# Third pair of a seven-product down projection: its last three products among the next up panels

## The chip, the cores and the metric

The kernel runs on one core of a Trainium2 chip. The metric is the device time of one execution in microseconds (us). Each product of two fp32 matrices is made from fp32r halves: a "high" copy and a "low" remainder of each operand, and three matmuls (high by high, low by high, high by low).

## The reference, cut to what matters

One decoder layer over 512 tokens of width 1024: a token-mixing part with attention and a recurrence, a squared-ReLU MLP of inner width 4096, and a gated embedding. The change touches only the MLP:

```python
h = h + _rmsnorm(mix, g_post_mix[l])
hn = _rmsnorm(h, g_pre_mlp[l])
u = jnp.square(jax.nn.relu(hn @ w_up[l]))
h = h + _rmsnorm(u @ w_down[l], g_post_mlp[l])
gate = jax.nn.sigmoid(_rmsnorm(h, g_ple[l]) @ w_ple_gate[l])
```

## The kernel before, in words

The inner width of 4096 is cut into eight **eighths** of 512. Each eighth has two up panels and two down panels of 128x2048 in `wst`. Six eighths are taken in three pairs, `PAIRED = 3`, and the last two (`LATE = 2`) one by one.

A **pair** q computes eight up tiles of 128x512 (f = 0 to 7, four panels u0 to u3, two tiles each, `up_products`, L2020). The down projection of a pair is a 2x2 block product made with seven block products instead of eight. They are numbered 1 to 7 and run in `ORDER = (3, 6, 2, 1, 5, 4, 7)` by `seventh` (L2036), 24 matmuls each. Products 3, 6, 2 and 1 of a pair come right behind its up panels. Products 5, 4 and 7 of the pairs 0 and 1 stand between the up panels of the next pair. The third pair has no next pair, so its 5, 4 and 7 stand alone, one behind the other.

Each weight block goes through a two-deep buffer `Whi`/`Wlo`: ScalarE writes the high copy (`use_high`, L732, activation at L737), VectorE the remainder (`use_low`, L1113, at L1116). The table `uses` gives the order, and a block may be converted when the use two places ahead of it is over on TensorE. Products 4 and 7 need a sum of weight blocks first, which VectorE makes (`weight_sum`, L1119, at L1131: the fourth and the fifth sum of a pair). The left operands lie in a ring of five slots in `Uhi`/`Ulo` (`left_high`, `left_low`). A product goes to two PSUM banks, `QB[4]` and `QB[5]` or `QB[6]` and `QB[7]` in turn, and VectorE adds them to `ACC` (`accumulate`, L1156, two adds at L1165). `QB` is `PB[4:] + PB[:4]`, so `QB[4]` is called bank0 in the lists of the order.

The two **late eighths** follow: four up tiles, then the down projection in two halves nh of 512 columns, 48 matmuls each. Of the first late eighth the up tiles go to `QB[0..3]`, half nh=0 of the down projection to `QB[4..7]`, half nh=1 to `QB[0..3]`. ScalarE writes the relu into a buffer `relu`, its square into `usq`, and the high copy into `Uhi`. Its panels are converted by `hi` (L725, at L729) and `lo` (L1103, at L1107). Before the down result is added to `Y`, VectorE must join the seven accumulators with eight adds (`combine` at L1551, the last at L1584, which counts `dn_ev` to 1). TensorE waits for that count ahead of the first down product.

Each engine runs its instructions in the order in which the code gives them. SyncE issues the DMAs in its own order: `load_slot` for pairs, `load_panel` for single panels.

Of the kernel before, what the change touches and what calls it, by code (L numbers as in the profile page):

```python
# [16 lines left out]
P = 128  # L17
SEQ, DM, DFF, PLE = 512, 1024, 4096, 256
# [18 lines left out]
EIGHTHS, PAIRED, LATE = 8, 3, 2  # L37
SKIP = 8 * PAIRED
# [66 lines left out]
def build(nc, xn, wst, gpre, gvec, gpost, pos, w2, ctab, lmask, eye, out):  # L105
# [3 lines left out]
    with ctx:  # L109
# [93 lines left out]
        relu = view(aU, 1024).rearrange("p (a n) -> p a n", a=2)  # L203
        usq = view(aU + 1024, 1024).rearrange("p (a n) -> p a n", a=2)
        gain1 = view(aU + 2048, 1024)
# [134 lines left out]
        up_mm = sem("up_mm")  # L340
        up_relu = sem("up_relu")
        up_sq = sem("up_sq")
# [108 lines left out]
        def last_use(g):  # L451
# [10 lines left out]
            if g < G_GATE:  # L462
                e, c = (g - G_MLP) // 4, (g - G_MLP) % 4
                return (up_mm, 4 * e + 2 * c + 2) if c < 2 else (dn_mm, 8 * e + 4 * (c - 2) + 4)
# [61 lines left out]
        uses += [(PAIRED - 1, i) for i in (5, 4, 7)]  # L526
# [10 lines left out]
        for q in range(PAIRED):  # L537
            for name in ("u0", "u1", "u2", "u3", "b12", "b22", "b11", "b21"):
# [55 lines left out]
        def _(sp):  # L594
# [41 lines left out]
            for q in range(PAIRED):  # L636
# [22 lines left out]
                if q < PAIRED - 1:  # L659
                    load_slot(q + 1, "u0")  # L660
                else:
                    sp.dma_start(raw[:, G_MLP % 2, :], wst[G_MLP + SKIP]).then_inc(raw_in[G_MLP % 2], 16)
                split_of(q, 1)
                if q < PAIRED - 1:
                    load_slot(q + 1, "u1")
                else:
                    sp.dma_start(raw[:, (G_MLP + 1) % 2, :],
                                 wst[G_MLP + 1 + SKIP]).then_inc(raw_in[(G_MLP + 1) % 2], 16)
            sp.wait_ge(op_lo, 14 * PAIRED)
# [47 lines left out]
        def _(act):  # L717
# [252 lines left out]
            def gate_hi(c):  # L970

                g = G_GATE + c
                act.wait_ge(raw_in[g % 2], 16 * (g // 2 + 1))
                act.wait_ge(*((up_mm, 4 * LATE) if c < 2 else last_use(g - 2)))
                nc.scalar.activation(gate_w(Xhi, c), raw[:, g % 2, :], ACT.Copy).then_inc(hi_done, 1)
# [21 lines left out]
            for q in range(PAIRED):  # L997
# [41 lines left out]
                use_high(*((q + 1, "u0") if q < PAIRED - 1 else (q, 5)))  # L1039
                left_high(q, 5, 1)  # L1040
                left_high(q, 4, 0)
            q = PAIRED - 1
            use_high(q, 4)
            left_high(q, 4, 1)
            left_high(q, 7, 0)
            use_high(q, 7)
            left_high(q, 7, 1)
            act.wait_ge(m_mm, 7 * PAIRED - 1)
            hi(G_MLP, 16 * (G_MLP // 2 + 1))
            act.wait_ge(m_mm, 7 * PAIRED)  # L1050
            hi(G_MLP + 1, 16 * ((G_MLP + 1) // 2 + 1))

            for e in range(LATE):
                for c in range(4):
                    if c < 2:
                        for f in range(2 * c, 2 * c + 2):
                            u = 4 * e + f
                            act.wait_ge(up_mm, u + 1)
                            nc.scalar.activation(relu[:, f % 2, :], QB[(0 if e == 0 else 4) + f][:, :],
                                                 ACT.Relu).then_inc(up_relu, 1)  # L1060
                            act.wait_ge(up_relu, u + 1)
                            if u >= 2:
                                act.wait_ge(up_lo, u - 1)
                            nc.scalar.activation(usq[:, f % 2, :], relu[:, f % 2, :], ACT.Square).then_inc(up_sq, 1)
                            act.wait_ge(up_sq, u + 1)
                            nc.scalar.activation(Uhi[:, f, :], usq[:, f % 2, :], ACT.Copy).then_inc(up_hi, 1)
                    if e == 1 and c >= 2:
                        continue
                    hi(G_MLP + 2 + 4 * e + c)
# [27 lines left out]
        def _(dve):  # L1097
# [388 lines left out]
            for q in range(PAIRED):  # L1486
# [46 lines left out]
                use_low(*((q + 1, "u0") if q < PAIRED - 1 else (q, 5)))  # L1533
                left_low(q, 5, 1)
                left_low(q, 4, 0)
            q = PAIRED - 1
            weight_sum(q, "S", "T", "S", ALU.subtract, ("b21",), 4)
            accumulate(q, 1)
            use_low(q, 4)
            left_low(q, 4, 1)  # L1540
            left_low(q, 7, 0)
            weight_sum(q, "T", "T", "Q", ALU.add, (), 5)
            accumulate(q, 5)
            use_low(q, 7)
            left_low(q, 7, 1)
            accumulate(q, 4)
            lo(G_MLP)
# [5 lines left out]
            accumulate(q, 7)  # L1553
# [5 lines left out]
            combine(3, 5, ALU.add)  # L1559

            for e in range(LATE):
                for c in range(4):
                    if c < 2:
                        for f in range(2 * c, 2 * c + 2):
                            u = 4 * e + f
                            dve.wait_ge(up_hi, u + 1)
                            dve.wait_ge(up_sq, u + 1)
                            V2.tensor_tensor(Ulo[:, f, :], usq[:, f % 2, :], Uhi[:, f, :].bitcast(fp32),
                                             ALU.subtract).then_inc(up_lo, 1)
# [683 lines left out]
```

## Time and profile before

| What | us |
|---|---|
| median of 3 runs | 734.73 |
| lowest and highest | 733.27, 735.40 |
| profiled execution | 735.45 |
| its span, first to last instruction | 733.7 |
| TensorE busy (PE) | 707.8 |
| VectorE busy (DVE) | 451.9 |
| ScalarE busy (ACT) | 366.0 |

The span of the trace is 1.75 us shorter than the time of the same execution. The mean granted TensorE clock is 0.990. A matmul of 128x512 takes about 0.39 us in the trace, and one starts 0.227 us behind the other when nothing is waited for, so that they overlap; what counts is the distance from start to start.

### The profile page before, as it was taken

The page shows a single profiled execution, that of the slowest core. Times are in us where ns is not written, and L with a number is a line of the kernel's source. Part 1 is how long each engine was busy: PE and PEld are TensorE (multiplying, and loading weights), DVE is VectorE, ACT ScalarE, POOL GpSimd, SP SyncE. Part 2 cuts the span into 40 slices and gives each one's busy share as a digit, 9 for nine tenths or more (in the row PEclk, how much of TensorE's full clock was granted, in tenths as well). Part 3 has the DMA queues.
Part 4 walks back from the last instruction along what each step waited for, and adds up shares of the span by engine and source line. Part 5 has one row for each costly group of instructions (what it writes and reads, how often), then busy time and mean ns, then how long its engine had stood idle before and what let it go on. Part 6 is the DMA issues. An engine that isn't in the chain of part 4 may idle for free. (4 is left out here: it accounts for less than half of the span.)

```text
span 733.7 us, 10218 instructions
## 1 busy us (share of the span) xinstructions
PE 707.8 (96%) x4182; PEld 568.6 (78%) x4182; DVE 451.9 (62%) x645; ACT 366.0 (50%) x565; POOL 20.8 (3%) x22
## 2 busy tenths in 40 slices
PE   6999999999999989999999999999999799999898
PEld 5889888888655547887887888878887688888687
DVE  3587773356766563256369748694669956429644
ACT  6674553656556554347545444543545333254741
POOL 2000000000002020003000000000000000000000
PEclk9999999999999997999999999999999999999999
DMA  9605333330211002731213251134113033223102
GB/s 351 226 21 192 115 116 116 115 115 1 87 58 45 15 11 105 272 158 53 73 47 116 85 201 58 58 115 173 58 58 115 24 120 115 77 96 114 59 14 101
DMA packets 13838, 74.31 MB, mean 101 GB/s; under 512 B 1824, under 2 KB 3904, under 8 KB 6112
## 3 DMA queue, kind: packets, MB, share of 16 engines
q1 hardware_dynamic: 13392, 70.56, 26.8%
q0 software_dynamic: 256, 3.11, 1.1%
q8 instruction: 33, 0.54, 0.3%
q14 instruction: 13, 0.11, 0.0%
q10 hardware_dynamic: 144, 0.00, 0.0%
HBM read 70.51 MB, written 2.10 MB: 99 GB/s over the span
## 5 line engine op out<-in xcount | busy, mean ns | idle before, releaser
L1639 PE MATMUL bank<-Xhi,Whi 128*128 128x512 f32 (+1 forms) x480 | 187.3, 390 | 2.2 <-DVE Wlo L1452 1.0
L1641 PE MATMUL bank<-Xhi,Wlo 128*128 128x512 f32 (+1 forms) x480 | 185.4, 386 | 0.0
L1640 PE MATMUL bank<-Xlo,Whi 128*128 128x512 f32 (+1 forms) x480 | 185.3, 386 | 0.0
L1639 PE MATMUL bank<-Whi,Uhi 128*128 128x512 f32 (+1 forms) x304 | 118.3, 389 | 4.1 <-DVE Wlo L1116 3.9
L1640 PE MATMUL bank<-Wlo,Uhi 128*128 128x512 f32 (+1 forms) x304 | 115.7, 381 | 0.0
L1641 PE MATMUL bank<-Whi,Ulo 128*128 128x512 f32 (+1 forms) x304 | 115.6, 380 | 0.0
L1639 PEld LDWEIGHTS bank<-Xhi,Whi 128*128 128x128 f32 x480 | 90.2, 188 | 26.3 <-issue 6.9
L1641 PEld LDWEIGHTS bank<-Xhi,Wlo 128*128 128x128 f32 x480 | 90.2, 188 | 18.3
L1640 PEld LDWEIGHTS bank<-Xlo,Whi 128*128 128x128 f32 x480 | 90.2, 188 | 17.1
L1107 DVE TENSOR_TENSOR Wlo<-raw,Whi 128x2048 fp32r<-128x2048 f32 x28 | 64.1, 2290 | 51.5 <-ACT Whi L729 51.5
L729 ACT ACTIVATE Whi<-raw 128x2048 fp32r<-128x2048 f32 x30 | 57.4, 1913 | 43.9 <-PE bank L1641 35.2
L1116 DVE TENSOR_TENSOR Wlo<-arena,Whi 128x2048 fp32r<-128x2048 f32 x20 | 45.8, 2290 | 45.4 <-ACT Whi L737 45.4
L1639 PEld LDWEIGHTS bank<-Whi,Uhi 128*128 128x128 f32 (+1 forms) x304 | 57.4, 189 | 19.6 <-DVE Wlo L1116 7.5
L737 ACT ACTIVATE Whi<-arena 128x2048 fp32r<-128x2048 f32 x20 | 38.4, 1919 | 55.8 <-PE bank L1641 45.0
L1641 PEld LDWEIGHTS bank<-Whi,Ulo 128*128 128x128 f32 (+1 forms) x304 | 57.4, 189 | 11.0
L1640 PEld LDWEIGHTS bank<-Wlo,Uhi 128*128 128x128 f32 (+1 forms) x304 | 57.6, 189 | 10.7 <-issue 0.2
L902 ACT ACTIVATE arena<-arena 128x512 f32<-128x512 f32 (+3 forms) x56 | 32.1, 575 | 34.7 <-DVE arena L1410 28.5
L1116 DVE TENSOR_TENSOR Wlo<-raw,Whi 128x2048 fp32r<-128x2048 f32 x13 | 29.7, 2288 | 24.2 <-ACT Whi L737 24.2
L737 ACT ACTIVATE Whi<-raw 128x2048 fp32r<-128x2048 f32 x13 | 24.9, 1916 | 35.2 <-PE bank L1641 32.3
L1639 PE MATMUL bank<-Whi,Xhi 128*128 128x256 f32 (+2 forms) x120 | 39.5, 329 | 0.8 <-ACT arena L918 0.8
L1640 PE MATMUL bank<-Wlo,Xhi 128*128 128x256 f32 (+2 forms) x120 | 38.5, 321 | 0.0
L1641 PE MATMUL bank<-Whi,Xlo 128*128 128x256 f32 (+2 forms) x120 | 38.5, 321 | 0.0
(232 smaller groups left out, 885.4 us busy)
## 6 DMA issues: line engine op xcount, KB each, us to landing
raw<-wst SPq DMA_DIRECT2D x43, 1024.0 KB, 4.8
arena<-wst SPq DMA_DIRECT2D x16, 1024.0 KB, 4.9
arena<-ctab POOLq DMA_DIRECT2D x1, 2880.0 KB, 9.9
arena<-xn SPq DMA_DIRECT2D x4, 512.0 KB, 5.7
arena<-xn SPq DMA_DIRECT2D x1, 2048.0 KB, 7.8
out<-arena SPq DMA_DIRECT2D x7, 256.0 KB, 2.0
arena<-gpost SPq DMA_DIRECT2D x2, 512.0 KB, 6.3
arena<-arena SPq DMA_DIRECT2D x8, 64.0 KB, 2.0
```

The source lines that it names most:

```text
L729: nc.scalar.activation(Whi[:, wsl(g), :], raw[:, g % 2, :], ACT.Copy).then_inc(hi_done, 1)
L737: nc.scalar.activation(Whi[:, (n + 1) % 2, :], source, ACT.Copy).then_inc(use_hi, 1)
L902: nc.scalar.activation(sr, sr, ACT.Exp, bias=mneg[:, n:n + 1], scale=-1.0, accum_out=den[:, n:n + 1]).then_inc(p_exp, 1)
L1107: nc.vector.tensor_tensor(Wlo[:, wsl(g), :], raw[:, g % 2, :], Whi[:, wsl(g), :].bitcast(fp32), ALU.subtract).then_inc(lo_done, 1)
L1116: V2.tensor_tensor(Wlo[:, (n + 1) % 2, :], use_ready(q, name)[1], Whi[:, (n + 1) % 2, :].bitcast(fp32), ALU.subtract).then_inc(use_lo, 1)
L1639: mm(out_ap, w[0], x[0], start=start, stop=False, **kw)
L1640: mm(out_ap, w[0], x[1], start=False, stop=False, **kw)
L1641: return mm(out_ap, w[1], x[0], start=False, stop=stop, **kw)
```

## The change

`SKIP` grows by two panels: the two up panels of the seventh eighth (the first late one) are handled as u0 and u1 of a fourth "pair" that has only these two. The up tiles go through the pair machinery (`use_high`, `use_low`, `square`, `f_mm`, `f_relu`, `f_sq`). TensorE's order becomes u0, product 5, u1, product 4, product 7. Then come the two halves of the down projection of this eighth, now with a wait for `m_acc` (all accumulations of the pairs) ahead of half nh=0 and one for `f_relu` ahead of half nh=1, in place of the wait for `dn_ev`. The high and low copies of these four activations go into ring slots 2, 3, 4 and 0 (`LATE_AT`). The last eighth's activations are squared in place in `U[:, 4:8]` in place of the buffers `relu` and `usq`. `gain1` moves to the arena's start and its load no longer waits for `op_lo`. The eight combining adds follow one another behind the conversion of the second down panel.

```diff
-EIGHTHS, PAIRED, LATE = 8, 3, 2
-SKIP = 8 * PAIRED
+EIGHTHS, PAIRED = 8, 3
+SKIP = 8 * PAIRED + 2
...
-        uses += [(PAIRED - 1, i) for i in (5, 4, 7)]
+        uses += [(PAIRED, "u0"), (PAIRED - 1, 5), (PAIRED, "u1"), (PAIRED - 1, 4), (PAIRED - 1, 7)]
...
# SyncE
-            sp.wait_ge(op_lo, 14 * PAIRED)
+                load_slot(q + 1, "u1")
+            for m in range(2):
+                split_of(PAIRED, f"u{m}")
+                sp.dma_start(raw[:, (G_MLP + m) % 2, :],
+                             wst[G_MLP + m + SKIP]).then_inc(raw_in[(G_MLP + m) % 2], 16)
             sp.dma_start(gain1, gpost[1:2, :].partition_broadcast(P)).then_inc(gain1_in, 16)
...
# ScalarE
+            def late_high(f, slot):
+
+                act.wait_ge(f_sq, 8 * PAIRED + f + 1)
+                nc.scalar.activation(Uhi[:, slot, :], U[:, f, :], ACT.Copy).then_inc(up_hi, 1)
...
+            act.wait_ge(m_mm, M_AT[p, 5] + 1)
+            late_high(0, LATE_AT[0])
+            square(q, 2)
+            use_high(p, 7)
+            square(q, 3)
+            act.wait_ge(m_mm, M_AT[p, 4] + 1)
             hi(G_MLP, 16 * (G_MLP // 2 + 1))
+            late_high(1, LATE_AT[1])
+            late_high(2, LATE_AT[2])
+            act.wait_ge(m_mm, M_AT[p, 7] + 1)
+            late_high(3, LATE_AT[3])
             hi(G_MLP + 1, 16 * ((G_MLP + 1) // 2 + 1))
...
# VectorE
+            late_low(0, LATE_AT[0])
+            use_low(p, 7)
+            accumulate(p, 4)
             lo(G_MLP)
+            late_low(1, LATE_AT[1])
+            late_low(2, LATE_AT[2])
+            accumulate(p, 7)
+            late_low(3, LATE_AT[3])
             lo(G_MLP + 1)
             dve.wait_ge(m_acc, 14 * PAIRED)
...
# TensorE
-            for i in (5, 4, 7):
-                seventh(PAIRED - 1, i)
+            up_products(PAIRED, 0)
+            seventh(PAIRED - 1, 5)
+            up_products(PAIRED, 1)
+            seventh(PAIRED - 1, 4)
+            seventh(PAIRED - 1, 7)
...
+                if nh == 1:
+                    pe.wait_ge(f_relu, 8 * PAIRED + 4)
+                else:
+                    pe.wait_ge(m_acc, 14 * PAIRED)
```

TensorE behind product 7 of the third pair, before. Bank0 and bank1 hold product 7, bank4 the first up tile of the late eighth; Xhi and Whi are the high copies of activations and weights.

```order
2819 L1639 MATMUL bank1<-Whi,Uhi 128x512
2820 L1640 MATMUL bank1<-Wlo,Uhi 128x512
2821 L1641 MATMUL bank1<-Whi,Ulo 128x512
2822 L1639 MATMUL bank4<-Xhi,Whi 128x512 [waits lo_done,f_relu]
2823 L1640 MATMUL bank4<-Xlo,Whi 128x512
```

The same place, after:

```order
2915 L1644 MATMUL bank1<-Whi,Uhi 128x512
2916 L1645 MATMUL bank1<-Wlo,Uhi 128x512
2917 L1646 MATMUL bank1<-Whi,Ulo 128x512
2918 L1644 MATMUL bank0<-Whi,Uhi 128x512 [waits up_lo,m_acc,lo_done]
2919 L1645 MATMUL bank0<-Wlo,Uhi 128x512
```

Behind product 7 stood an up tile in a bank of its own; now the down product stands there, in the bank that product 7 has just filled, and it waits for the accumulation.

VectorE at the end of the third pair, before (Wlo<-arena or raw is a conversion of a weight block, Ulo one of a left operand, arena<-arena,bank an accumulation):

```order
522 L1116 TENSOR_TENSOR Wlo<-arena,Whi 128x2048 [waits use_hi]
523 L1153 TENSOR_TENSOR Ulo<-arena,Uhi 128x512 [waits op_hi]
524 L1165 TENSOR_TENSOR arena<-arena,bank2 128x512 [waits m_acc,m_mm]
525 L1165 TENSOR_TENSOR arena<-arena,bank3 128x512
526 L1107 TENSOR_TENSOR Wlo<-raw,Whi 128x2048 [waits hi_done]
527 L1165 TENSOR_TENSOR arena<-arena,bank0 128x512 [waits m_acc,m_mm]
528 L1165 TENSOR_TENSOR arena<-arena,bank1 128x512
529 L1107 TENSOR_TENSOR Wlo<-raw,Whi 128x2048 [waits hi_done]
```

VectorE at the same place, after:

```order
526 L1118 TENSOR_TENSOR Wlo<-arena,Whi 128x2048 [waits use_hi]
527 L1167 TENSOR_TENSOR arena<-arena,bank2 128x512 [waits m_acc,m_mm]
528 L1167 TENSOR_TENSOR arena<-arena,bank3 128x512
529 L1109 TENSOR_TENSOR Wlo<-raw,Whi 128x2048 [waits hi_done]
530 L1543 TENSOR_TENSOR Ulo<-arena,Uhi 128x512 [waits up_hi] x2
531 L1167 TENSOR_TENSOR arena<-arena,bank0 128x512 [waits m_acc,m_mm]
532 L1167 TENSOR_TENSOR arena<-arena,bank1 128x512
533 L1543 TENSOR_TENSOR Ulo<-arena,Uhi 128x512 [waits up_hi]
534 L1109 TENSOR_TENSOR Wlo<-raw,Whi 128x2048 [waits hi_done]
```

Two remainders of activations now stand between the panel's conversion and the accumulation of product 7, and a third behind it.

VectorE, the combining adds, after:

```order
534 L1109 TENSOR_TENSOR Wlo<-raw,Whi 128x2048 [waits hi_done]
535 L1548 TENSOR_TENSOR arena<-arena 128x2x512 [waits m_acc]
536 L1548 TENSOR_TENSOR arena<-arena 128x2x512 [waits dve_seq] x6
537 L1577 TENSOR_TENSOR arena<-arena 128x2x512 [waits dve_seq]
538 L1584 TENSOR_TENSOR arena<-arena,bank0 128x512 [waits dn_ev,dn_mm]
539 L1584 TENSOR_TENSOR arena<-arena,bank1 128x512 [waits dn_ev,dn_mm]
```

All eight adds now stand in one row behind the second down panel's conversion and ahead of the evictions of the first down half; before, four stood ahead of the late activations and four behind two of them.

## Rows read from the trace of the kernel before

**Rows 1.** The page: busy time by engine, and granted clock in 40 slices.

```profile
PE 707.8 (96%) x4182; PEld 568.6 (78%) x4182; DVE 451.9 (62%) x645; ACT 366.0 (50%) x565; POOL 20.8 (3%) x22
...
PEclk9999999999999997999999999999999999999999
```

**Rows 2.** TensorE's waits, 400 to 734 us: total, times, longest.

```profile
PE bank L1639 <- DVE Wlo L1116: 3.9, 2, 2.0
PE bank L2016 <- DVE arena L1595: 2.3, 2, 1.7
```

**Rows 3.** Timeline of TensorE: start, duration, line, tiles, [idle before].

```profile
568.40 0.50 PE L1639 MATMUL bank<-Whi,Uhi 128*128 128x512 f32 x1
...
573.74 0.39 PE L1641 MATMUL bank<-Whi,Ulo 128*128 128x512 f32 x1
576.08 0.50 PE L1639 MATMUL bank<-Whi,Uhi 128*128 128x512 f32 x1 [1.95 <-DVE Wlo L1116]
576.42 0.39 PE L1640 MATMUL bank<-Wlo,Uhi 128*128 128x512 f32 x1
...
590.97 0.39 PE L1639 MATMUL bank<-Xhi,Whi 128*128 128x512 f32 x1
...
612.50 0.39 PE L1641 MATMUL bank<-Xhi,Wlo 128*128 128x512 f32 x1
613.12 0.47 PE L1639 MATMUL bank<-Whi,Uhi 128*128 128x512 f32 x1 [0.23 <-issue]
613.43 0.39 PE L1640 MATMUL bank<-Wlo,Uhi 128*128 128x512 f32 x1
```

**Rows 4.** Stretches: length, busy PE, PEld, DVE, ACT, POOL, granted clock, DMA, GB/s.

```profile
486.00:556.00 70.00, 70.00 (x309) 57.99 (x310) 45.97 (x37) 31.93 (x35) 0.00 (x0) 1.00 0.29 106
...
568.00:576.00 8.00, 6.13 (x26) 4.44 (x25) 7.21 (x8) 2.95 (x3) 0.00 (x0) 1.00 0.00 0
576.00:584.00 8.00, 5.97 (x25) 4.66 (x26) 7.21 (x8) 4.29 (x3) 0.00 (x0) 1.00 0.00 0
```

**Rows 5.** Timeline of TensorE: first and last start at the lower clock.

```profile
585.03 0.52 PE L1641 MATMUL bank<-Whi,Ulo 128*128 128x512 f32 x1
...
588.68 0.39 PE L1641 MATMUL bank<-Whi,Ulo 128*128 128x512 f32 x1
```

**Rows 6.** Timeline of VectorE, 571 to 593 us.

```profile
573.74 2.29 DVE L1116 TENSOR_TENSOR Wlo<-arena,Whi 128x2048 fp32r<-128x2048 f32 x1 [0.79 <-ACT Whi L737]
575.95 1.29 DVE L1153 TENSOR_TENSOR Ulo<-arena,Uhi 128x512 fp32r<-128x512 f32 x2
577.15 2.28 DVE L1131 TENSOR_TENSOR arena<-arena 128x2048 f32<-128x2048 f32 x1
...
591.17 1.29 DVE L1165 TENSOR_TENSOR arena<-arena,bank 128x512 f32<-128x512 f32 x2 [3.46 <-PE bank L1641]
593.12 2.29 DVE L1107 TENSOR_TENSOR Wlo<-raw,Whi 128x2048 fp32r<-128x2048 f32 x1 [0.66 <-ACT Whi L729]
595.33 4.99 DVE L1551 TENSOR_TENSOR arena<-arena 128x1024 f32<-128x1024 f32 x4
```

**Rows 7.** Timeline of ScalarE: a high copy kept waiting, and one late activation.

```profile
579.47 1.92 ACT L737 ACTIVATE Whi<-arena 128x2048 fp32r<-128x2048 f32 x1 [4.73 <-DVE arena L1131]
...
603.34 0.63 ACT L1066 ACTIVATE Uhi<-arena 128x512 fp32r<-128x512 f32 x1
```

**Rows 8.** Second pair's product 5, then u1: timelines of ScalarE, VectorE, TensorE.

```profile
497.21 1.92 ACT L737 ACTIVATE Whi<-arena 128x2048 fp32r<-128x2048 f32 x1 [4.23 <-PE bank L1641]
...
499.16 2.29 DVE L1116 TENSOR_TENSOR Wlo<-arena,Whi 128x2048 fp32r<-128x2048 f32 x1 [5.26 <-ACT Whi L737]
...
502.39 0.39 PE L1639 MATMUL bank<-Xhi,Whi 128*128 128x512 f32 x1
```

**Rows 9.** Timeline of VectorE: evictions of a down half.

```profile
622.27 2.73 DVE L1576 TENSOR_TENSOR arena<-arena,bank 128x512 f32<-128x512 f32 x4 [3.28 <-PE bank L1641]
```

**Rows 10.** Stretches around the other fall of the clock (columns as in rows 4).

```profile
272.00:274.00 2.00, 0.32 (x16) 0.00 (x0) 1.93 (x6) 0.81 (x2) 1.13 (x1) 1.00 0.00 0
...
276.00:278.00 2.00, 2.00 (x11) 1.48 (x11) 1.82 (x12) 1.03 (x3) 0.00 (x0) 0.50 0.58 246
...
282.00:284.00 2.00, 2.00 (x16) 1.48 (x14) 0.20 (x1) 1.74 (x3) 0.00 (x0) 0.50 0.00 0
```

**Rows 11.** Timeline of SyncE: loads of the two first late panels.

```profile
550.44 0.33 SPq L662 DMA_DIRECT2D raw<-wst  x1
562.63 0.33 SPq L667 DMA_DIRECT2D raw<-wst  x1
```

More of the change, by code:

```diff
@@ L536, in build @@
         IN, filled = {}, [0] * 5
-        for q in range(PAIRED):
-            for name in ("u0", "u1", "u2", "u3", "b12", "b22", "b11", "b21"):
+        for q in range(PAIRED + 1):
+            for name in ("u0", "u1", "u2", "u3", "b12", "b22", "b11", "b21")[:8 if q < PAIRED else 2]:
                 n = SLOTS[q][HOME[name]]
@@ L1051, in _ @@
+            late_high(2, LATE_AT[2])
+            act.wait_ge(m_mm, M_AT[p, 7] + 1)
+            late_high(3, LATE_AT[3])
             hi(G_MLP + 1, 16 * ((G_MLP + 1) // 2 + 1))
[L1053 to L1069, printed above, removed]
+            for g in range(G_MLP + 2, G_MLP + 4):
+                hi(g)
@@ L1070, in _ @@
+            for f in range(4):
+                v = 8 * q + 4 + f
+                act.wait_ge(f_mm, v + 1)
+                nc.scalar.activation(U[:, 4 + f, :], QB[4 + f][:, :], ACT.Relu).then_inc(f_relu, 1)
+                act.wait_ge(f_relu, v + 1)
+                nc.scalar.activation(U[:, 4 + f, :], U[:, 4 + f, :], ACT.Square).then_inc(f_sq, 1)
+                late_high(4 + f, f)
+                if f % 2:
+                    hi(G_MLP + 4 + f // 2)
             gate_hi(0)
@@ new lines, in _ @@
+            up_products(PAIRED, 0)
[3 more added lines that the diff above has]
+            seventh(PAIRED - 1, 7)
+            for nh in range(2):
+                g = G_MLP + nh
+                pe.wait_ge(lo_done, g + 1)
+                if nh == 1:
+                    pe.wait_ge(f_relu, 8 * PAIRED + 4)
+                else:
+                    pe.wait_ge(m_acc, 14 * PAIRED)
+                order = [(k, t) for k in range(4) for t in range(TT)]
+                if nh == 1:
+                    order = [(k, t) for t in range(TT) for k in range(4)]
+                for k, t in order:
+                    if nh == 0 and t == 0:
+                        pe.wait_ge(up_lo, k + 1)
+                    left = tuple(b[:, LATE_AT[k], t * P:(t + 1) * P] for b in (Uhi, Ulo))
+                    done = three(QB[4 * (1 - nh) + t][:, :], left, W(g, k * 512, (k + 1) * 512), k == 0, k == 3)
+                    if k == 3:
+                        done.then_inc(dn_mm, 1)
@@ L2107, in _ @@
+            for f in range(4):
+                g = G_MLP + 2 + f // 2
+                pe.wait_ge(lo_done, g + 1)
+                pe.wait_ge(dn_ev, f + 2)
+                for k in range(KT):
+                    o = k * 256 + (f % 2) * P
+                    done = three(QB[4 + f][:, :], W(g, o, o + P), X(k, slice(0, SEQ)), k == 0, k == KT - 1)
+                done.then_inc(f_mm, 1)
             pe.wait_ge(dn_ev, 8 + 1)
```

145 lines of the change are left out of this document (49 added, 96 removed).

## The prediction

> **What bounds the kernel now.** I read the page first: TensorE is busy for 707.8 of 733.7 us and no other engine comes near that [rows 1]. So the path is TensorE's, and a change that keeps its 4182 matmuls and transposes can only win or lose where TensorE stands still or runs at the lower clock. Next I read its waits over the second part of the span: two waits for a VectorE conversion, 3.9 us together, are the only long ones in the MLP [rows 2]. The timeline puts them ahead of products 4 and 7 of the third pair, at 576.08 and 583.77, 1.95 us each [rows 3]. From 486 to 556 us, where the third pair's up panels stand among the second pair's last products, TensorE is busy for 70.00 of 70.00 us [rows 4].
>
> Why it waits: VectorE works without a pause there, 7.21 us in each 8 [rows 4]. Product 7 needs the fifth weight sum. VectorE makes it at 577.15, behind the conversion for product 4 (573.74) [rows 6]. ScalarE has waited 4.73 us for it when it starts the high copy at 579.47 [rows 7]. Then come 1.92 for that copy and 2.29 for the remainder, while one product covers only 5.44 us of TensorE's time (24 starts of 0.227).
>
> **The change part by part.** I count in distances from start to start of matmuls.
>
> 1. The two stalls go. From 573.74 to 576.08 are 2.34 us where 0.23 would do, and the next start takes 0.34 in place of 0.23 [rows 3]: 2.11 + 0.11 = 2.22, and the second stall has the same 1.95, so 4.44 together. In the new order an up panel of 48 matmuls, 10.9 us, stands ahead of product 5 and of product 4. VectorE has time for both sums while TensorE works on those.
>
> 2. The lower clock behind the second stall goes. From 585.03 to 588.68 are nine distances, 3.65 us, where nine of 0.227 make 2.04 [rows 5]: 1.61. I put this down to the idling ahead of it, since the clock stays at 1.00 from 486 to 556 without idling [rows 4]. Check of 1 and 2: from 568.40 to 590.97 are 22.57 us for 72 matmuls that need 16.33 [rows 3]. That is 6.24 lost, of which 0.11 is a small delay at 568.40 that stays. 4.44 + 1.61 = 6.05, and 0.08 is rounding; I take 6.05.
>
> 3. The wait ahead of the first down product goes. Before, TensorE waits there for the last combining add. From 612.50 to 613.12 are 0.62, and then 0.31 [rows 3]: 0.39 + 0.08 = 0.47.
>
> 4. A new wait comes. The first down product goes to the banks that product 7 has just filled, so it waits for VectorE's two adds. Before, these ran at 591.17 for 1.29 [rows 6] beside the up tile that started at 590.97 [rows 3]. Now TensorE starts 0.05 behind them (as at 576.08, behind a VectorE end at 573.74 + 2.29 = 576.03). So it restarts 1.34 behind the point where it would have been 0.20 ahead of it: 1.54, and 0.11 for the next start: 1.65. The bounds: 0 if something covered the adds, and 2.22, a whole stall of rows 3, if VectorE came to them late. I take 1.65, since the row is that of the same two adds. Is VectorE late? Counted from the end of product 4, it starts the panel's remainder at 1.95 (593.12 less 591.17), is free 2.21 later (595.33 less 593.12), and the two new remainders take 0.60 each (1.29 for two, overlapped) [rows 6]. That is 5.36, and product 7 ends at 5.44. It just fits.
>
> The Trainium skill (PSUM — Partial Sum Buffer, Terms) says that TensorE and VectorE may not use the same bank and quadrant at once. By it nothing of the adds' time can lie beside this product's writes, so the 1.65 stands. Without the rule the sum would be better by 1.65. No trace here shows a collision.
>
> 5. Conversions for the new order. u1, product 7 and the first down panel each have one product's 5.44 us for their conversion. The precedent is u1 of the third pair: high copy at 497.21, remainder from 499.16 for 2.29, so ready at 501.45, and TensorE takes it without idling at 502.39 [rows 8]. Slack 0.94, cost nothing. If that cover were gone, each 0.1 us beyond it would cost 0.1. The conversion for u0 takes the place in the queues of that for product 5, and the small delay at 568.40 stays.
>
> 6. Late activations. The relu, square and high copy of four tiles move ahead, into the two up panels. The fourth high copy (0.63 [rows 7]) can only start when product 7 is over, since its slot is read until then. The down product needs it for its last quarter, 36 matmuls or 8.2 us behind its start; its remainder is ready at about 1.9. Cost nothing. Squaring in place changes no count and no duration that a row shows, cost nothing.
>
> 7. The eight combining adds. They no longer stand ahead of the first down half. From the end of product 7: adds for the product 1.29, high copy of the second down panel until 2.5, its remainder until 4.8. Eight adds at 4.99 / 4 = 1.25 [rows 6] follow until 14.8, four evictions of 2.73 [rows 9] until 17.5, and the next remainder of 2.29 until 19.8. TensorE wants those banks and that panel at 1.3 + 96 starts of 0.227 = 23.1. Slack 3.3, cost nothing; what is late next is nothing on this chain.
>
> 8. DMAs. The panels u0 and u1 are loaded from the places in SyncE's queue where the first two late panels were loaded, at 550.44 and 562.63 [rows 11]. The two first down panels are asked for when u0 and u1 have been converted, over 20 us before use. `gain1` comes earlier and waits for nothing. Cost nothing. Behind the last up tile all engines do what they did.
>
> Sum: 6.05 + 0.47 - 1.65 = 4.87 us less. Against the profiled execution: 735.45 - 4.87 = 730.6, span 728.8. That execution lies 0.7 above the median, and the difference should carry over to it: 734.73 - 4.87 = **729.9**.
>
> **The rivals.**
>
> *A. The lower clock comes back behind the new wait.* The engine idles for about 1.4 us there. For it: a fall stood behind the second of two idle spells of 1.95 us, and another behind a stretch in which TensorE worked 0.32 of 2 us [rows 10]. Against it: none stood behind the first spell, at 576.08 [rows 4], nor behind the tail's two waits of 2.3 us together [rows 2]. A fall as in rows 5 costs 1.61: 731.5. A long one as in rows 10, where the clock is at 0.50 from 276 to 284, costs at least 4 of those 8 us: 733.9 or more. The Trainium skill (TensorE: Matmul & The Clock Gate, A second HAM failure mode: psum-queue depth-cycling) names small idles between groups of matmuls, from cycling through PSUM banks, as a cause of lost clock. That speaks against this change, and it would give 731.5.
>
> *B. A conversion stall stays ahead of product 7.* It has only product 4 as cover. For it: the same single cover failed twice in rows 3. Against it: there a weight sum stood in the way, which now has an up panel's time. Price one stall of 2.22: 732.1.
>
> *C. The new wait is covered, or the idle spells cost more than I count.* Price up to 1.65 the other way: 728.2. Against it: the list of the order puts the wait right ahead of the product.
>
> *D. Slower: the combining adds run late.* Place: VectorE between product 7 and the last eighth's first up tile, which needs the evictions queued behind all eight adds. Slack 3.3, and 4.87 more before the gain is used up: it decides from 8.2 us of delay. If each add took twice its 1.25, the chain would be 10.0 longer: TensorE waits 6.7, and the time is 734.73 - 4.87 + 6.7 = 736.6. Against it: adds of this size take the same in all rows, and VectorE is less loaded there than in the stretches of rows 4.
>
> *E. The change doesn't do what it says:* the order shows it does, so this has no chance worth a number.
>
> **How the numbers follow.** Forecast 0.72. A short 0.11 and long 0.03. B 0.07. C 0.04. D 0.03. The forecast's own range is 729.0 to 730.8, from the scatter of the three runs. The range 728.5 to 731.9 takes in the forecast, the short form of A and part of the others. It leaves out the full size of B and C, the long A and D, less than 2 in 10. A measurement of this kernel can tell about 0.3% from no change, 2.2 us, so faster means below 732.5: 0.72 + 0.11 + 0.04 and most of B, 0.91. Within: the long A and a rest of B, 0.06. Slower: D, 0.03.
>
> **What would show each step.** In the profile after: no idle spell on TensorE ahead of products 5, 4 and 7 (1, 5); clock 1.00 from there to the tail (2, A); one wait of about 1.4 us ahead of the first down product, released by an accumulation (4); no wait ahead of the last eighth's first up tile (7, D); VectorE's accumulation of product 7 starting with that product's end (4). TensorE's time from the start of u0 to the end of the last up tile should be 360 x 0.227 + 1.7, about 83.4 us. I am wrong if a second stall shows in that stretch, or if the clock falls in it.

## The result, and the profile after

| What | before | after |
|---|---|---|
| median, 12 runs each, us | 735.26 | 732.18 |
| lowest and highest | 731.69, 736.32 | 729.92, 732.86 |
| profiled execution | 735.45 | 732.41 |
| its span | 733.7 | 730.6 |

The ratio is 0.9958, with an interval of 0.9944 to 0.9972: 3.1 us faster. The forecast was 4.87 us, and its range of 728.5 to 731.9 doesn't hold 732.18.

The page of the changed kernel, busy time and granted clock, answers to [rows 1]:

```profile
PE 707.4 (97%) x4182; PEld 568.9 (78%) x4182; DVE 451.4 (62%) x645; ACT 365.8 (50%) x565; POOL 20.8 (3%) x22
...
PEclk9999999999999997999999999999999999999999
```

TensorE's waits of the changed kernel from 400 to 734 us (total, times, longest), beside [rows 2]:

```profile
PE bank L2021 <- DVE arena L1600: 2.3, 2, 1.7
PE bank L1644 <- issue: 1.4, 1, 1.4
PE bank L1644 <- DVE Wlo L1454: 1.0, 1, 1.0
```

The two waits for a weight conversion are gone. One wait of 1.4 us has come, and the tail's waits are the same as before. The view names no releaser for the new wait (`issue`); VectorE's timeline and hide_wait below do. The stretches around the third pair, beside [rows 4]:

```profile
568.00:576.00 8.00, 8.00 (x36) 6.34 (x35) 8.00 (x9) 4.19 (x5) 0.00 (x0) 1.00 0.37 131
576.00:584.00 8.00, 8.00 (x37) 6.60 (x37) 2.73 (x2) 3.03 (x3) 0.00 (x0) 1.00 0.00 0
...
600.00:608.00 8.00, 7.03 (x32) 5.47 (x30) 6.20 (x8) 3.89 (x5) 0.00 (x0) 1.00 0.12 31
...
680.00:684.00 4.00, 3.53 (x10) 2.81 (x11) 3.19 (x5) 3.08 (x4) 0.00 (x0) 0.64 0.02 6
```

TensorE is busy for 8.00 of 8 us where it was for 6.13 and 5.97. The granted clock stays at 1.00 from 288 to 680 us. Then, from 680 to 684, it is 0.64. The same instructions of the kernel before stand 4.64 us later, and the clock is 1.00 there (stretch and TensorE's timeline of before):

```profile
684.00:688.00 4.00, 3.00 (x15) 2.38 (x14) 2.98 (x5) 3.72 (x5) 0.00 (x0) 1.00 0.01 2
685.11 0.47 PE L1639 MATMUL bank<-Xhi,Whi 128*128 128x512 f32 x1 [1.00 <-DVE Wlo L1452]
```

TensorE's timeline of the changed kernel shows the new wait and that fall:

```profile
606.64 0.39 PE L1646 MATMUL bank<-Whi,Ulo 128*128 128x512 f32 x1
608.45 0.47 PE L1644 MATMUL bank<-Whi,Uhi 128*128 128x512 f32 x1 [1.43 <-issue]
608.76 0.40 PE L1645 MATMUL bank<-Wlo,Uhi 128*128 128x512 f32 x1
...
678.49 0.98 PE L2021 MATMUL bank<-ident_s,arena 128*128 128x128 f32 x7 [1.70 <-DVE arena L1600]
680.47 0.47 PE L1644 MATMUL bank<-Xhi,Whi 128*128 128x512 f32 x1 [1.00 <-DVE Wlo L1454]
...
681.34 0.63 PE L1644 MATMUL bank<-Xhi,Whi 128*128 128x512 f32 x1
...
684.65 0.39 PE L1646 MATMUL bank<-Xhi,Wlo 128*128 128x512 f32 x1
```

VectorE's timeline around the new wait and the combining adds, beside [rows 6] and [rows 9]:

```profile
603.58 2.29 DVE L1109 TENSOR_TENSOR Wlo<-raw,Whi 128x2048 fp32r<-128x2048 f32 x1 [0.67 <-ACT Whi L721]
605.78 1.29 DVE L1543 TENSOR_TENSOR Ulo<-arena,Uhi 128x512 fp32r<-128x512 f32 x2
607.07 1.29 DVE L1167 TENSOR_TENSOR arena<-arena,bank 128x512 f32<-128x512 f32 x2
...
611.74 8.78 DVE L1548 TENSOR_TENSOR arena<-arena 128x1024 f32<-128x1024 f32 x7
620.55 1.23 DVE L1577 TENSOR_TENSOR arena<-arena 128x1024 f32<-128x1024 f32 x1
621.88 2.48 DVE L1584 TENSOR_TENSOR arena<-arena,bank 128x512 f32<-128x512 f32 x4
624.28 2.28 DVE L1109 TENSOR_TENSOR Wlo<-raw,Whi 128x2048 fp32r<-128x2048 f32 x1
```

The accumulation of product 7 starts at 607.07 and ends at 608.36, and TensorE starts at 608.45. From 606.64 to 608.45 are 1.81 us where 0.23 would do, and 0.31 in place of 0.23 follow: 1.58 + 0.08 = 1.66.

**Where the 3.1 us come from.** ScalarE's relu of the last up tile, before and after:

```profile
656.95 0.60 ACT L1059 ACTIVATE arena<-bank 128x512 f32<-128x512 f32 x1 [3.51 <-PE bank L1641]
652.30 0.60 ACT L1066 ACTIVATE arena<-bank 128x512 f32<-128x512 f32 x1 [3.51 <-PE bank L1646]
```

From TensorE's start of product 5 or u0 behind product 1 (568.40 before [rows 3], 568.65 after) to there are 88.55 and 83.65 us: 4.90 gained, for 4.87 forecast. Ahead of it the changed kernel's execution is 0.25 late. Behind it the span ends 76.75 us later before, and 78.30 after: 1.55 lost. So -4.90 + 0.25 + 1.55 = -3.10. The question is what the tail lost, since no instruction of it was changed.

### The profile page after: what moved, and what is told of

It is laid out like the page before. It is cut to its first block, busy times and chain, and to the rows that moved or that the text cites. A ratio compares the mean times of both kernels' runs of the same rounds, so it can differ in the third digit from the quotient of the medians.

```text
span 730.6 us, 10212 instructions
## 1 busy us (share of the span) xinstructions
PE 707.4 (97%) x4182; PEld 568.9 (78%) x4182; DVE 451.4 (62%) x645; ACT 365.8 (50%) x565; POOL 20.8 (3%) x22
## 4 chain that ended last, share of the span: by engine, by line
PE 89%; ACT 4%; DVE 3%; issue 3%; DMA 1%; DVEq 0%; ACTq 0%
PE bank L1644 27%; PE bank L1646 25%; PE bank L1645 25%; PE bank L1954 2%; PE bank L1831 2%; PE bank L1966 2%; PE bank L1686 1%; PE bank L1760 1%; ACT Whi L721 1%; ACT arena L894 1%; DVE arena L1616 1%; PE bank L1970 1%; DMA arena<-xn 1%; PE bank L1810 0%; PE bank L1848 0%
## 5 line engine op out<-in xcount | busy, mean ns | idle before, releaser
L1109 DVE TENSOR_TENSOR Wlo<-raw,Whi 128x2048 fp32r<-128x2048 f32 x26 | 59.5, 2290 | 48.5 <-ACT Whi L721 48.5
```

Of the source, the lines that this page charges most:

```text
L1109: nc.vector.tensor_tensor(Wlo[:, wsl(g), :], raw[:, g % 2, :], Whi[:, wsl(g), :].bitcast(fp32), ALU.subtract).then_inc(lo_done, 1)
```

## The experiments

In this section a **fall** is a stretch of some microseconds in which TensorE's granted clock is 0.50, and "filled" means that extra matmuls whose results nobody reads stand in a wait. A mean granted clock comes with the span of every run, not only with the profiled one. The spans fall into classes by it. The table gives spans in us, in brackets how many runs. Runs with values between these or at 0.985 to 0.990 that the columns don't hold are left out (five of the 41 of before, five of the first 12 after).

| Kernel | 0.998 to 1.000 | 0.995 | 0.993 | 0.991 | 0.985 |
|---|---|---|---|---|---|
| before (first chip, 41 runs) | 729.8 to 729.9 (4) | 729.4 to 730.7 (14) | 731.5, 732.1 (2) | 733.1 to 734.4 (10) | 736.5 to 737.3 (6) |
| after, 12 runs of the result | | | 728.1 (2) | 729.7 to 731.0 (5) | |
| again_after | 726.2 to 726.5 (6) | | | 729.9 to 730.2 (6) | |
| after_3 | 726.0 to 726.3 (4) | | 728.1, 728.2 (2) | 729.8 to 730.3 (4) | |
| tail_fill | 724.8 (1) | 726.7 to 727.0 (3) | 728.2 to 729.4 (7) | | |
| hide_wait, hide_wait_2 | 723.4 (1) | 725.2 to 725.8 (6) | 727.1 to 728.3 (4) | 727.6 to 728.3 (7) | |
| before_fill | 729.2 to 729.8 (7) | 730.0 (1) | 731.8 (1) | 733.6 (1) | |

A class is no more than a mean clock: which falls a run has is known for the profiled ones only, and one value can stand for different falls in different kernels. At 0.995 the profiled run of before has two short falls (again_before), that of hide_wait a shortened one near 275 us. A long fall near 275 us ([rows 10]) lies ahead of the change; 11 of the 16 profiled runs have one, among them runs of both kernels, and five don't. In the changed kernel it makes the difference between 0.998 and 0.991.

The profiled runs can also be compared without the classes. Two distances are free of what happens ahead of the third pair: from TensorE's start of product 5 (u0 in the changed kernel) to its first gate product in the tail (the first matmul with the gate's weights, behind the transposes), and from there to the span's end.

| Profiled run | clock 0.50 near 275 us | start to gate product, us | gate product to end, us | clock falls in the tail |
|---|---|---|---|---|
| before | yes | 568.40 to 685.11: 116.71 | 48.6 | no |
| again_before | no | 564.41 to 679.50: 115.09 | 50.1 | yes |
| before_fill | no | 564.13 to 679.21: 115.08 | 50.0 | yes |
| no_sums | no | 564.22 to 675.08: 110.86 | 50.1 | yes |
| after | yes | 568.65 to 680.47: 111.82 | 50.1 | yes |
| again_after | no | 564.59 to 676.40: 111.81 | 50.1 | yes |
| tail_fill | yes | 569.01 to 680.81: 111.80 | 48.6 | no |
| square_apart | yes | 568.89 to 680.71: 111.82 | 50.1 | yes |
| hide_wait | short | 566.29 to 676.73: 110.44 | 48.6 | no |
| hide_wait_2 | yes | 568.11 to 678.57: 110.46 | 48.5 | no |
| hide_shift | yes | 568.65 to 680.68: 112.03 | 50.1 | yes |

The last column but one has two values: a fall in the tail costs 1.5 us.

### Both kernels again, for the clock of each run

again_before, unchanged:

> The kernel before, unchanged, for the span and the granted clock of each of its runs. Theory 1 (the change gained its 4.9 us in the MLP, but the half clock that stood behind the stalls of before turns up behind the waits of the tail in most runs): the mean clock of the runs takes few distinct values, about 0.002 apart for each fall of some 3.4 us, and the times go with it in steps of 1.6 us. Theory 2 (the tail of the changed kernel is slower for another reason, and the clock is the same in both): the clock is about 0.990 in all runs and the times don't go with it. Ratio to before 1.000 in both.

Ratio 1.0003 (0.9971 to 1.0035), and the times go with the clock, but not evenly: 0.995 and 0.998 have nearly the same spans. Its profiled run shows what [rows 3 to 5] don't: a fall between the two stalls. TensorE's timeline:

```profile
572.10 0.50 PE L1639 MATMUL bank<-Whi,Uhi 128*128 128x512 f32 x1 [1.95 <-DVE Wlo L1116]
...
573.98 0.63 PE L1640 MATMUL bank<-Wlo,Uhi 128*128 128x512 f32 x1
...
576.54 0.62 PE L1640 MATMUL bank<-Wlo,Uhi 128*128 128x512 f32 x1
...
579.78 0.50 PE L1639 MATMUL bank<-Whi,Uhi 128*128 128x512 f32 x1 [0.32 <-DVE Wlo L1116]
```

Product 7 starts 7.68 us behind product 4 (579.78 less 572.10). In the profiled run of before it is 7.69, from 576.08 [rows 3] to this line:

```profile
583.77 0.50 PE L1639 MATMUL bank<-Whi,Uhi 128*128 128x512 f32 x1 [1.95 <-DVE Wlo L1116]
```

The slower matmuls have eaten the second stall: 0.32 us of idling in place of 1.95. A fall that lies there cost nothing, since the next product waits for VectorE's conversion in any case. This run has a second fall from 679.50 to 682.96, in the tail.

again_after, unchanged:

> The changed kernel, unchanged. Theory 1: runs of about 728.1 us span at clock 0.993, without a fall in the tail, and runs of 729.7 to 731 at 0.989 to 0.991 with one; the median about 3 us under before. Theory 2: one cluster of times, with no tie to the clock.

Ratio 0.9947 (0.9920 to 0.9975). There are two tight clusters, at 0.998 and 0.991. The profiled run is of the first and has the tail's fall even so. As expected in kind, not in number: I had expected the faster cluster to be the one without it.

### The tail's waits filled

```diff
+            def fill(bank, n):
+
+                for _ in range(n):
+                    mm(bank[:, :], Uhi[:, 0, 0:P], Uhi[:, 0, :], start=True, stop=True)
...
+                    if a == 1 and part == 0 and t == TT - 1:
+                        fill(QB[3], 6)
                     pe.wait_ge(h_done, TT * a + t + 1 + part)
...
             turn_h(1)
+            fill(QB[7], 3)
```

> The changed kernel, with nine extra matmuls whose results nobody reads: six in TensorE's wait of 1.7 us ahead of the last transposes, three in the wait of 1.0 us ahead of the gate products. They fit into the waits, so by themselves they cost nothing. Theory 1: the clock no longer falls in the tail, its mean is 0.993 in nearly all runs, and the median is 1.6 to 2.3 us under that of the changed kernel, near 729.9 (ratio to before 0.993). Theory 2: no gain, ratio to before 0.9958 as without them.

Ratio 0.9942 (0.9916 to 0.9969). Two stretches of its profiled run, and its first gate product:

```profile
676.00:680.00 4.00, 3.70 (x25) 3.03 (x25) 2.93 (x7) 1.92 (x5) 0.00 (x0) 1.00 0.00 0
680.00:684.00 4.00, 3.71 (x19) 2.75 (x18) 3.19 (x5) 3.48 (x5) 0.00 (x0) 1.00 0.02 6
680.81 0.47 PE L1644 MATMUL bank<-Xhi,Whi 128*128 128x512 f32 x1 [0.29 <-DVE Wlo L1454]
```

The clock stays at 1.00. The nearest comparison is the profiled run of square_apart (below), which has the same two falls ahead, at 168 and near 276 us, and starts this product at 680.71. Its tail has the fall and takes 50.1 us, this one 48.6. The run at 0.999 has a span of 724.8, which is 1.6 under the 726.4 of the changed kernel; it is a single run and wasn't profiled. The median didn't drop as I had expected: 7 of 11 runs have the 0.993 of this kernel with the fall near 275 us, against 6 of 12 with that fall in again_after. So the tail's fall comes of its own waits and costs 1.5 to 1.6 us.

### The stalls of before filled

```diff
             for i in (5, 4, 7):
+                if i == 4:
+                    pe.wait_ge(f_relu, 8 * PAIRED)
+                if i != 5:
+                    for _ in range(8):
+                        mm(QB[0][:, :], Xhi[:, 0, 0:P], Xhi[:, 0, :], start=True, stop=True)
                 seventh(PAIRED - 1, i)
```

> The kernel before, with eight extra matmuls whose results nobody reads in each of TensorE's two waits of 1.95 us, ahead of products 4 and 7 of the third pair. They fit into the waits: the stalls stay for the work that counts, only the idling goes. Theory 1 (idling brings the clock down, wherever it stands): no fall around 575 to 590 us, and the span of 1.6 us less in such runs than before has with a fall there, so about 728.1 us in runs with no other fall but one in the tail. Theory 3 (the clock falls at about the same rate in any case, and the idling only says where): as many falls as before, in the tail instead, and the time of before.

Ratio 0.9972 (0.9944 to 0.9999). Neither theory was right. The fall at the stalls is gone: seven runs have 0.998 where most runs of before without the fall near 275 us have 0.995. But their span of about 729.5 is that of before with one fall more. So the fall removed there had cost nothing, as again_before's timeline shows (115.09 and 115.08 us in the table), and the one that stays is the tail's:

```profile
576.00:584.00 8.00, 7.86 (x35) 6.17 (x34) 6.65 (x6) 3.50 (x3) 0.00 (x0) 1.00 0.21 66
...
680.00:684.00 4.00, 4.00 (x16) 3.18 (x16) 3.20 (x3) 2.03 (x3) 0.00 (x0) 0.71 0.02 4
```

before_tail_fill fills the tail's waits of the kernel before, by the diff of tail_fill:

> The kernel before with the nine extra matmuls in the tail's waits, and nothing changed at the third pair's stalls. Theory F (a fall that comes between the two stalls costs nothing, since TensorE waits for VectorE there anyway; only the tail's fall costs): runs without the fall at 275 us drop from 729.6 to about 728.0, with the mean clock going from 0.995 to 0.998. Theory 1 as I had it in the prediction (the fall at the stalls costs 1.6 us): these runs come out at 729.6 with 0.998.

Ratio 0.9992 (0.9963 to 1.0021). Two runs without the fall at 275 us have 728.0 and 728.1: theory F's number. A third has 729.8 at 0.998, which is Theory 1's. The other nine have 733.0 to 734.3 at 0.990 and 0.991. The profiled one is of these and has the fall near 275 us, the clock at 0.63 from 584 to 588 and 1.00 in the tail. So in before the fall at the stalls has two places. Between the stalls it is free, and then the tail had one too, in both profiled runs without the fall near 275 us (again_before and, with the stalls filled, before_fill). Behind the second stall it costs 1.6 us (116.71 less 115.09), and then the tail had none: the profiled run of before shows none there, and these nine lie where before lay without the filling (733.1 to 734.4), so there was nothing in their tail to take away. The run of 729.8 wasn't profiled; a fall behind the second stall would give it (728.1 + 1.6), so that place may not be bound to the fall near 275 us.

### The stalls' cause

This kernel leaves out nearly all of the third pair's last two weight sums, so its output isn't the layer's.

```diff
+                w = 8 if q == PAIRED - 1 and count > 3 else PAN
-                V2.tensor_tensor(at_slot(q, into), at_slot(q, one), at_slot(q, other), op).then_inc(wsum, 1)
+                V2.tensor_tensor(at_slot(q, into)[:, 0:w], at_slot(q, one)[:, 0:w], at_slot(q, other)[:, 0:w],
+                                 op).then_inc(wsum, 1)
```

> The kernel before, where the third pair's fourth and fifth weight sums are made over 8 of 2048 columns only, so that their 2.29 us each on VectorE are all but gone; the blocks of products 4 and 7 are therefore not the sums they should be. My reading of the stalls (VectorE's load delays the sums and with them the conversions): both waits of 1.95 us go, 4.4 us less, and with the fall of the clock behind them up to 6.0 us less. If one product is too short a cover for a conversion as such (rival B): stalls stay, at more than half their length.

Ratio 0.9935 (0.9907 to 0.9963). No wait for a conversion ahead of the third pair's products is left. Its twelve runs lie from 725.2 to 730.8. Three of them, at 0.998, have 725.2, against about 729.5 for before_fill in the same class: 4.3, where step 1 had 4.44. The two profiled runs, both without the fall near 275 us and with one in the tail, give 4.22 (115.08 less 110.86), and the restarts of two products, 0.19 together, stay. So a single product does cover a conversion, and VectorE's two sums made the stalls.

### The new wait, taken away and made longer

```diff
-                    pe.wait_ge(m_acc, 14 * PAIRED)
+                    pe.wait_ge(m_acc, 14 * PAIRED - 2)

-                order = [(k, t) for k in range(4) for t in range(TT)]
+                order = [(k, t) for k in range(3) for t in (2, 3, 0, 1)] + [(3, t) for t in range(TT)]
...
-                    if nh == 0 and t == 0:
+                    if nh == 0 and t == (0 if k == 3 else 2):
                         pe.wait_ge(up_lo, k + 1)
+                    if nh == 0 and (k, t) == (0, 0):
+                        pe.wait_ge(m_acc, 14 * PAIRED)
```

> The changed kernel, with the first down half starting on the two banks that VectorE has long emptied (token tiles 2, 3, then 0, 1), and the wait for the accumulation of product 7 only ahead of tile 0. My step 4 says that the wait of 1.43 us goes: the first down product comes 1.65 us earlier, and the span is 1.65 shorter in runs with the same count of clock falls. If the wait isn't the accumulation but the conversion of the panel, the wait stays and nothing is gained.

> The changed kernel with tiles 2 and 3 first in the down half, a second time, for more of its runs: spans of 723.4, 725.3 to 725.8 and 727.7 as before, with the tail's fall in less than half of them. If the 7 runs were luck, most runs have it: 725.0 (mean clock 0.998) and 728.6 (0.991).

Ratios 0.9907 (0.9874 to 0.9940) and 0.9919 (0.9895 to 0.9943). The wait is gone, so it was the accumulation that TensorE had waited for. It brings 1.37 us and not the 1.65 that I had expected: 111.82 against 110.44 and 110.46 in the table. From product 7's last matmul to the first down product are still 0.41 us in place of 0.23, and the next start takes 0.34: 0.29 of a restart stay, and no run shows what they come of. The runs at 1.000 and 0.999, one of each kernel, agree: 723.4 is 1.4 under tail_fill's 724.8.

The profiled run of hide_wait (725.3 at 0.995) has a shortened fall near 275 us and none in the tail:

```profile
276.00:280.00 4.00, 4.00 (x18) 1.94 (x14) 2.60 (x10) 3.24 (x8) 0.00 (x0) 0.50 0.07 27
280.00:284.00 4.00, 4.00 (x22) 3.04 (x21) 0.93 (x2) 2.75 (x3) 0.00 (x0) 0.65 0.00 0
```

That of hide_wait_2 (727.1 at 0.993) has the long one and none in the tail. Two stretches and its first gate product:

```profile
668.00:676.00 8.00, 6.30 (x37) 5.07 (x35) 6.70 (x16) 2.66 (x8) 0.00 (x0) 1.00 0.00 0
676.00:684.00 8.00, 6.42 (x34) 5.33 (x35) 6.70 (x8) 6.53 (x10) 0.00 (x0) 1.00 0.01 3
678.57 0.47 PE L1644 MATMUL bank<-Xhi,Whi 128*128 128x512 f32 x1 [1.00 <-DVE Wlo L1454]
```

So this edit takes the wait and, in both profiled runs, the tail's fall with it. The seven runs at 0.991, 727.6 to 728.3, weren't profiled; they lie under the 728.6 that I had given to a run with a fall in the tail as well. No version was faster: 8 to 9 in a thousand under before. With the tail filled too (both diffs):

> The changed kernel with both edits: tiles 2 and 3 first in the down half, and the nine extra matmuls in the tail's waits. Theory 1: each takes its own part, 1.65 us for the wait and 1.6 us for the fall in the tail: runs without any fall at about 723.2 us span, runs with only the fall at 275 us at about 726.7, and none with a fall in the tail. If the falls only move, the second part isn't gained, and the runs are those of the first edit alone (723.4, 725.3 to 725.8, 727.7).

Ratio 0.9917 (0.9888 to 0.9946), seven runs from 727.0 to 728.2 and one of 725.2. The filling adds nothing, as it would where no fall was left in the tail for it to take away. My expectation of 726.7 was missed by 0.3 to 1.5.

The wait made longer:

```diff
                     pe.wait_ge(m_acc, 14 * PAIRED)
+                    pe.wait_ge(lo_done, G_MLP + 2)
```

> The changed kernel, with the wait ahead of the first down product made longer: TensorE also waits there for the conversion of the second down panel. By my rows it starts 4.8 us behind product 7 in place of 1.3, so 3.5 us more idling. Rival A of the prediction (idling here brings the clock down): the clock is at 0.50 for some 3.5 us behind this wait, and the span is 3.5 + 1.6 = 5.1 us longer. If the clock doesn't fall here even so: 3.5 us longer, no more.

Ratio 1.0004 (0.9975 to 1.0034), and a fall comes behind the wait. TensorE's timeline:

```profile
611.23 0.76 PE L1644 MATMUL bank<-Whi,Uhi 128*128 128x512 f32 x1 [5.05 <-DVE Wlo L1109]
611.79 0.63 PE L1645 MATMUL bank<-Wlo,Uhi 128*128 128x512 f32 x1
...
615.16 0.40 PE L1644 MATMUL bank<-Whi,Uhi 128*128 128x512 f32 x1
```

The wait is 5.05 us where the changed kernel has 1.43. The nine distances from 611.23 to 615.16 are 3.93 us in place of 2.04. Six of ten runs have 734.2 to 735.2 (clock 0.986 to 0.988), against 730.1 + 5.1 = 735.2; the profiled one is among them, and its fall in the tail is shorter (49.3 us from the gate product to the end). The other four have 730.6 and 732.1 to 732.3 and weren't profiled. Rival A's mechanism exists, but at 5.05 us of idling, while none of the profiled runs shows a fall behind 1.43.

### The tail moved in time

hide_shift is hide_wait with seven extra matmuls, 1.59 us, ahead of the last eighth:

```diff
                 pe.wait_ge(dn_ev, f + 2)
+                if f == 0:
+                    for _ in range(7):
+                        mm(QB[4][:, :], Xhi[:, 0, 0:P], Xhi[:, 0, :], start=True, stop=True)
```

> The changed kernel with tiles 2 and 3 first in the down half (which took the wait of 1.43 us away), and seven extra matmuls whose results nobody reads ahead of the last eighth's first up tile. They cost 1.59 us on TensorE, so its tail stands again where that of the changed kernel stands. Of the changed kernel 21 of 24 runs had a span that fits a fall of the clock in the tail, of the one without the wait 2 of 7 at most. Theory P (where the tail stands in time decides whether its waits bring the clock down): the fall comes back in most runs, spans of 726.6 without and 730.3 with the fall at 275 us. Theory W (the new wait ahead of the down product has a part in it): the fall stays away, 725.0 and 728.6.

Ratio 0.9966 (0.9941 to 0.9992). Two runs have 726.3 and 726.5 at 0.998, nine have 730.0 to 731.2 at 0.991, one has 728.4: the changed kernel's two clusters, 1.59 us of unused work for about 3 us of time. The clock is at 0.63 from 680 to 684, behind this line:

```profile
680.68 0.47 PE L1644 MATMUL bank<-Xhi,Whi 128*128 128x512 f32 x1 [1.00 <-DVE Wlo L1454]
```

That is Theory P's outcome, not W's: with the new wait gone and the tail put back, its fall is back. The extra matmuls come with the shift, and this run can't tell the two apart.

after_3, unchanged, on the same chip:

> The changed kernel, unchanged, beside the three others on one chip: spans of 726.4 (clock 0.998) and 730.1 (0.991) in most runs, that is with a fall in the tail, and 3.3 us under the runs of before of the same mean clock.

Ratio 0.9953 (0.9926 to 0.9980), as expected.

after_shift is the changed kernel with twenty such matmuls at the same place:

> The changed kernel with twenty extra matmuls whose results nobody reads ahead of the last eighth's first up tile, 4.54 us on TensorE, so that its tail stands where the tail of before stands in a run of the same kind. Theory P (the place in time of the tail's waits decides whether the clock falls behind them): runs with the fall at 275 us lose the fall in the tail, as the profiled run of before, and come out at 730.1 + 4.5 - 1.6 = 733.0 with a mean clock of 0.993; runs without it keep the tail's fall, 726.2 + 4.5 = 730.7 at 0.998. If the tail of the changed kernel falls for another reason than its place: 734.6 at 0.991.

Ratio 1.0003 (0.9976 to 1.0030). Three runs have a clock of 1.000 and 729.1 to 729.4: no fall at all, where I had expected the tail's. That is 724.8 + 4.5. One run has the 0.993 I had expected, with 732.5. Five have 735.3 to 735.5 at 0.991, and three more 734.1, 735.8 and 736.7 at 0.988 to 0.990. The profiled one, 735.3, has falls at 168 and near 276 us, and one in the tail (0.60 from 684 to 688), where I had expected none. These runs are nearer to the 734.6 of the expectation's other reading, that the tail falls for another reason than its place. Its first gate product starts at 685.36, that of the profiled run of before at 685.11, behind the same waits, with a fall in one and none in the other. So moving the tail does switch its fall off, but in the other kind of runs than I had said, and the place counted from the span's start doesn't decide alone. What does isn't shown.

### Squaring in place

```diff
-                nc.scalar.activation(U[:, 4 + f, :], U[:, 4 + f, :], ACT.Square).then_inc(f_sq, 1)
-                late_high(4 + f, f)
+                act.wait_ge(up_lo, 4)
+                nc.scalar.activation(U[:, f, :], U[:, 4 + f, :], ACT.Square).then_inc(f_sq, 1)
+                act.wait_ge(f_sq, v + 1)
+                nc.scalar.activation(Uhi[:, f, :], U[:, f, :], ACT.Copy).then_inc(up_hi, 1)
```

> The changed kernel with the squares of the last eighth written to another buffer (the first half of U) in place of squaring in place. My step 6 says that squaring in place costs and brings nothing: the same spans in each class of clock as the changed kernel, 726.0 to 726.5 at 0.998 and 729.8 to 730.3 at 0.991, and ScalarE's square takes 0.63 us in both. If writing over the operand costs something on ScalarE, its squares are shorter here.

Ratio 0.9932 (0.9905 to 0.9959), with four of six runs at 726.3 to 726.6 and 0.998; the other two have 730.8 and 731.1. ScalarE's square takes 0.63 us in both kernels, and the distance to the gate product is 111.82 us in both. Squaring in place has no share.

## Why the prediction was wrong, point by point

- **Step 1, the stalls: right.** There is no idling ahead of products 5, 4 and 7. The forecast was 4.44; no_sums, which leaves 0.19 of restarts, gives 4.22.
- **Step 2, the lower clock behind the second stall: this step failed.** I counted 1.61 us as gained because the fall of [rows 5] would go with the idling. It did go, and it was worth 1.6 us in the profiled run. What the runs showed in its place: another fall of this length stands in the changed kernel's tail, behind waits that hadn't changed, and costs 1.54 us there (50.13 less 48.59, the first gate product to the end of the span). In before a fall costs as much in either kind of run: with the one near 275 us it stands behind the second stall, and without it one stands between the stalls, where it is free, and one in the tail. So the clock gives nothing. Profiled run against profiled run, from product 5 or u0 to the end, before takes 165.30 us with the fall near 275 us and 165.19 without, the changed kernel 161.95 and 161.91: 3.35 and 3.28 us. The sum without step 2 is 4.44 + 0.47 - 1.65 = 3.26. By classes it is 3.3 too (about 733.4 and 730.1 at 0.991). Where the falls of a run that wasn't profiled stand is inferred from its clock and span alone.
- **Step 3, the old wait: right.** No wait for a combining add is left, 0.47.
- **Step 4, the new wait: right in place, cause and size**, 1.66 for 1.65. The two new remainders ended at 607.07 and product 7 at 607.03 (606.64 + 0.39): it just fitted, as counted. The Trainium skill (PSUM — Partial Sum Buffer, Terms) makes it an error for TensorE and VectorE to be on the same bank and quadrant at once. The kernel obeys it by this wait and paid it in full, and hide_wait shows that the choice of banks made 1.37 of it due. No run here provoked a collision.
- **Steps 5, 6 and 8: right, at nothing**, by TensorE's waits and, for the squares, by square_apart.
- **Step 7, the combining adds: right.** The next panel's remainder is ready at 626.6, that is 19.5 us behind product 7, for 19.8 forecast, and TensorE doesn't wait for it.
- **Rival A had the right mechanism at the wrong place.** I gave it 0.14 and held against it that the tail's two waits of 2.3 us together had brought no fall. In the changed kernel it is just these that bring it, with 1.0 us more ahead of the gate products, as tail_fill shows. That they brought none in one profile was no evidence for another execution. The Trainium skill (TensorE: Matmul & The Clock Gate, A second HAM failure mode: psum-queue depth-cycling) ties lost clock to frequent small idles between groups of matmuls. This case's trace agrees in kind only: three waits, of 0.6, 1.7 and 1.0 us, stand ahead of the fall in the tail, and in the profiled run of before they stand there without one. A's 731.5 was a gain of 3.2 us over the 734.73 it started from, the nearest to the 3.1 measured, though by way of another wait than the one I had applied it to.
- **Rivals B, C and D: no sign of them.** That B's 732.1 lies next to the measured 732.18 is chance: its stall isn't there. The range left no room for a fall that only moves and for both medians to come from mixed runs: those of before lie up to 8 us apart (731.3 to 739.1 in 29 runs), those of the changed kernel up to 5.

## What to carry to other kernels

Count a stall by the distance from start to start: that part of the forecast held to a few hundredths here (4.90 us for 4.87 up to the last up tile). A fall of the clock that stands behind a stall is not part of it. Price it at nothing until runs with and without it are seen, since here another turned up at later waits, and between two waits for another engine it was free. When a product is moved behind another, look at whose PSUM banks it takes: starting on the banks that were emptied longest ago took 1.37 of the 1.66 us away, by a change of order and of the wait's place alone.

## What was not expected of the hardware

The length of the idling doesn't say alone whether the clock falls to half: the same waits in the tail, 0.6, 1.7 and 1.0 us, had a fall in the changed kernel (gate products at 680.47), none in hide_wait_2 (678.57), and one again in hide_shift (680.68). Nor does the place counted from the start of the span: it was 676.40 with a fall in again_after and 676.73 without one in hide_wait. The long fall near 275 us comes in half of the runs of again_after and costs 3.7 us (726.4 to 730.1); nothing here tells what switches it. The profiled runs of tail_fill, after_shift and square_apart also have a fall at 168 us, where TensorE was busy for 4.00 of 4 us (stretches of after_shift, and the line of its timeline ahead of the fall):

```profile
166.70 2.76 PE L1927 MATMUL bank<-arena 64*128 64x32 f32 x48
168.00:172.00 4.00, 4.00 (x40) 3.96 (x39) 2.43 (x7) 0.46 (x2) 0.00 (x0) 0.67 0.00 0
280.00:284.00 4.00, 4.00 (x20) 2.29 (x18) 1.47 (x4) 3.16 (x8) 0.00 (x0) 0.50 0.00 0
```

The first slower matmul starts at 169.40. Just ahead of it ran a row of small matmuls, 48 of 64x32 in 2.76 us, and the same row had no fall behind it in the profiled runs of before and after (clock 1.00 from 168 to 172). Open stays what sets the class 0.985 of before, 736.3 to 737.3, which none of the changed kernel's 36 runs had.
